# Eight ramp slabs loaded at even distances up to tile 23, x times the norm's factor made in one pass, and mixer tasks behind the ramp dealt out to slab 18

## The diff under test

The ramp slabs are issued before places 2, 5, 8, ... 23 of the load list instead of 2, 6, 9, ... 28, and the ramp's steps take two blocks at a time at first, then one. x times the norm's factor is made for all blocks after tile 17, in four VectorE instructions; ScalarE then applies both scale and shift, where VectorE applied the scale block by block. The low parts of the first three quarters of h are made after the loop over tiles, not inside it. Mixer tasks 11 to 18 of the first layer stand behind other slabs.

```diff
-    late = {8: range(5), 9: (5,), 10: (6, 7), 11: (8,), 12: (9,), 13: (10, 11), 14: (12,), 15: (13, 14), 16: (15,),
-            17: (16, 17)}
-    return (n,) if l or n > 17 else late.get(n, ())
+    late = {8: range(5), 9: (5,), 10: (6, 7), 11: (8,), 12: (9,), 13: (10,), 14: (11, 12), 15: (13,), 16: (14, 15),
+            17: (16,), 18: (17, 18)}
+    return (n,) if l or n > 18 else late.get(n, ())
...
-RAMP_AT = [2, 6, 9, 13, 17, 21, 24, 28]
+RAMP_AT = [2, 5, 8, 11, 14, 17, 20, 23]
-RAMP_STEPS = [... zip((0, 4, 8, 10, 12, 13, 14, 15), (4, 8, 10, 12, 13, 14, 15, 16))]
+RAMP_STEPS = [... zip((0, 2, 4, 6, 8, 10, 12, 13, 14, 15), (2, 4, 6, 8, 10, 12, 13, 14, 15, 16))]
...
-            def to_h_first(c, shift):
+            def to_h_first(c, gs, shift):
...
-                    act(HF[:, k, :], HF[:, k, :], ACT.Identity, bias=shift[:, k:k + 1]).then_inc(s_hf, 1)
+                    act(HF[:, k, :], HF[:, k, :], ACT.Identity, scale=gs[:, k:k + 1],
+                        bias=shift[:, k:k + 1]).then_inc(s_hf, 1)
...
             for k in range(KT):
                 tile(k)
                 tile(16 + k)
-                if k % 4 == 0 and k:
-                    h_chunk_low(-1, k // 4 - 1)
+                if k == 1:
+                    e.wait_ge(s_rx, 1)
+                    for c in range(4):
+                        q = slice(4 * c, 4 * c + 4)
+                        tt(HF[:, q, :], X[:, q, :], bc(RS[:, :], 4), ALU.mult)
                 for q in RAMP_STEPS:
                     if k == q.stop - 1:
...
                         ended(0, q)
-                        settled(ended(1, q))
-                        if k == 3:
-                            e.wait_ge(s_rx, 1)
-                        for i in range(q.start, q.stop):
-                            scaled(i, gs, True)
+                        ended(1, q).then_inc(s_hs, q.stop - q.start)
+            for c in range(3):
+                h_chunk_low(-1, c)
```

More of the change, by code:

```diff
@@ L81 @@
 RAMP = 8
-RAMP_AT = [2, 6, 9, 13, 17, 21, 24, 28]
+RAMP_AT = [2, 5, 8, 11, 14, 17, 20, 23]
 WIDE = {0, 1, 2, 5, 6, 7, 10, 11, 12}
-RAMP_STEPS = [slice(_a, _b) for _a, _b in zip((0, 4, 8, 10, 12, 13, 14, 15), (4, 8, 10, 12, 13, 14, 15, 16))]
+RAMP_STEPS = [slice(_a, _b) for _a, _b in zip((0, 2, 4, 6, 8, 10, 12, 13, 14, 15), (2, 4, 6, 8, 10, 12, 13, 14, 15, 16))]
 def spread(first, last, n):
@@ L1630, in scalar @@
             for c in range(4):
-                to_h_first(c, MOD[:, SHIFT_A, :])
+                to_h_first(c, MOD[:, SCALE_A, :], MOD[:, SHIFT_A, :])
             high(RAMP)
@@ L1730, in modulation, with scaled @@
                 return MOD[:, 6 * l + piece, :]
-            def scaled(k, gs, first=False):
-                stt((HF if first else SQT)[:, k, :], X[:, k, :], gs[:, k:k + 1], RS[:, :], ALU.mult,
+            def scaled(k, gs):
+                stt(SQT[:, k, :], X[:, k, :], gs[:, k:k + 1], RS[:, :], ALU.mult,
                     ALU.mult).then_inc(s_hs, 1)
@@ L2596, in vector @@
             e.wait_ge(s_cb0, 4)
-            gs, sh = MOD[:, SCALE_A, :], MOD[:, SHIFT_A, :]
             for k in range(KT):
```

## The computation

```python
c_act = jax.nn.silu(c)
for l in range(DEPTH):
    mod = c_act @ w_ada[l] + b_ada[l]              # 2048 x 12288
    shift_a, scale_a, gate_a, shift_m, scale_m, gate_m = ...split(mod, 6)
    h = rms_norm(x, g_pre_mix[l]) * (1.0 + scale_a) + shift_a
    y = token_mixer(h, w_in[l], ...)               # first: proj = h @ w_in
    ...
```

## Baseline

| what | value |
|---|---|
| median of 3 executions | 3144.55 us (3142.89 to 3145.53) |
| the profiled execution's span | 3145.5 us |
| busy over the span: PE, DVE, ACT | 3075.0 us (98%), 2404.3 us (76%), 1529.5 us (49%) |
| chain that ended last: PE, DVE, ACT | 53%, 2%, 1% |
| ramp matmuls `bk<-hf,rampw`: records, busy, idle just before | 256, 65.6 us, 34.3 us |
| VectorE's tiles `raw<-raw,cb` in the whole program: number, mean | 192, 2283 ns |

### Profiler output for the unedited kernel

The page is one execution under the profiler, slowest core; times in us unless marked ns, Lnnn a source line. Parts: engine busy times, 40 slices in busy tenths (PEclk is TensorE's granted clock), DMA queues, the critical chain, the costliest instruction groups (busy, mean ns, idle before and its releaser), DMA issues.

```text
span 3145.5 us, 61783 instructions
## 1 busy us (share of the span) xinstructions
PE 3075.0 (98%) x26577; PEld 2931.5 (93%) x26577; DVE 2404.3 (76%) x2964; ACT 1529.5 (49%) x2232; POOL 0.2 (0%) x4
## 2 busy tenths in 40 slices
PE   5999999999999999999999999999999999999999
PEld 3889999999999988989999999999899999999998
DVE  7898999788888788776887666687688767556764
ACT  2465664343434556666534444445433556434454
POOL 0000000000000000000000000000000000000000
PEclk7999999999999999999999999999999999999999
DMA  9888869999999745665688666895555554654453
GB/s 409 337 301 331 318 254 349 346 334 350 337 339 342 254 163 212 218 225 175 231 298 307 221 223 240 283 303 202 217 181 189 215 190 158 213 179 159 148 188 121
DMA packets 137025, 791.05 MB, mean 251 GB/s; under 512 B 20081, under 2 KB 38641, under 8 KB 46001
## 3 DMA queue, kind: packets, MB, share of 16 engines
q1 hardware_dynamic: 119714, 769.33, 67.2%
q10 hardware_dynamic: 17040, 17.76, 1.6%
HBM read 769.28 MB, written 17.76 MB: 250 GB/s over the span
## 4 chain that ended last, share of the span: by engine, by line
PE 53%; DVE 2%; ACT 1%; issue 0%; ACTq 0%; DVEq 0%
PE bk L436 52%; DVE wl L1649 1%; PE bk L440 0%; ACT wh L949 0%; DVE pr L1649 0%; DVE Hst L1649 0%; DVE xl L1649 0%; DVE ss L1649 0%; DVE qa L1657 0%; DVE p L1649 0%; DVE X L1649 0%; DVE raw L1657 0%; ACT ln L949 0%; DVE hg L1657 0%; ACT rsy L949 0%
## 5 line engine op out<-in xcount | busy, mean ns | idle before, releaser
L1649 DVE TENSOR_TENSOR wl<-raw,wh 128x2048 fp32r<-128x2048 f32 (+1 forms) x481 | 1092.5, 2271 | 321.1 <-ACT wh L949 318.1
L436 PE MATMUL bk<-HX,wh 128*128 128x256 f32 (+1 forms) x8058 | 1105.8, 294 | 1.8 <-ACT wh L949 1.6
L949 ACT ACTIVATE wh<-raw 128x2048 fp32r<-128x2048 f32 x477 | 911.8, 1912 | 351.1 <-PE bk L436 322.7
L436 PEld LDWEIGHTS bk<-HX,wh 128*128 128x128 f32 x8058 | 1022.2, 188 | 53.4 <-ACT wh L949 2.4
L436 PE MATMUL bk<-HX,wl 128*128 128x256 f32 x4560 | 569.0, 277 | 5.2 <-DVE wl L1649 5.2
L436 PEld LDWEIGHTS bk<-HX,wl 128*128 128x128 f32 x4560 | 542.3, 188 | 7.1 <-DVE wl L1649 7.0
L436 PE MATMUL bk<-hb,wh 128*128 128x256 f32 (+1 forms) x3916 | 488.0, 282 | 0.1
L436 PEld LDWEIGHTS bk<-hb,wh 128*128 128x128 f32 x3916 | 468.2, 188 | 8.2 <-issue 0.3
L1657 DVE SCALAR_TENSOR_TENSOR raw<-raw,cb 128x2048 f32<-128x2048 f32 x192 | 437.5, 2283 | 14.8 <-DMA raw<-in_w_ada 14.7
L436 PE MATMUL bk<-hb,wl 128*128 128x256 f32 x2048 | 253.8, 276 | 0.0
L436 PEld LDWEIGHTS bk<-hb,wl 128*128 128x128 f32 x2048 | 242.5, 188 | 0.0
(11 more groups left out here) (313 smaller groups left out, 2584.1 us busy)
## 6 DMA issues: line engine op xcount, KB each, us to landing
raw<-in_w_ada SPq DMA_DIRECT2D x192, 1024.0 KB, 6.9
raw<-in_w_up SPq DMA_DIRECT2D x128, 1024.0 KB, 6.5
raw<-in_w_down SPq DMA_DIRECT2D x128, 1024.0 KB, 5.7
raw<-in_w_in SPq DMA_DIRECT2D x66, 1024.0 KB, 5.3
raw<-in_kv_w SPq DMA_DIRECT2D x33, 1024.0 KB, 4.9
raw<-in_w_out SPq DMA_DIRECT2D x32, 1024.0 KB, 5.4
raw<-in_s_w_in SPq DMA_DIRECT2D x32, 1024.0 KB, 4.9
raw<-in_fox_w_in SPq DMA_DIRECT2D x32, 1024.0 KB, 4.8
```

Of the source, the lines that this page charges most:

```text
L436: return e.matmul(o_, l_, r_, start=start, stop=stop, skip_group_check=True)
L949: return e.activation(o_, i_, f, **kw)
L1649: return e.tensor_tensor(o_, a_, b_, op)
```

## Forecast, written ahead of the run

Transfers bound the ramp, TensorE the rest. Of 4 us at the ramp's end 1 to 1.5 us stay; with most of slab 13's 1.9 us wait, about 3.5 us in all: 3141.0 us, between 3136.0 and 3145.0 us.

## Timing with the edit

The kernel needs nearly the same time, 0.21% more.

| | before | changed |
|---|---|---|
| median of 11 executions, us | 3144.47 (3141.47 to 3147.14) | 3150.57 (3148.86 to 3152.36) |
| ratio to before | | 1.0021, 95% interval 1.0012 to 1.0030 |
| span of the profiled execution, us | 3145.5 | 3147.9 |

The kernel became slower by 6.1 us. The spans lie only 2.4 us apart because the profiled execution of before was a long one: the changed kernel's span is 1.8 us under that execution's time (3149.66 us), and 3145.5 + 1.8 = 3147.3 us lies above all eleven executions of before in the table.

A forecast was written before the change was run, and what follows sets the result against it.

The forecast's parts named there:

- The ramp's end: End of the ramp: TensorE would finish at about 117.2 us, 4 us earlier, with eight matmuls behind the last block.
- The term of 0.8 us for VectorE's scaling: Last block of h in the ramp: VectorE no longer scales each block, taking 0.8 us off that block's path.
- The lead given back to VectorE: Behind the ramp: most of TensorE's 4 us becomes longer waits for low parts from busy VectorE, leaving 1 to 1.5 us.
- the first low part was forecast 0.7 us earlier: First split slab: its low part, begun at 119.64 us before, would start perhaps 0.7 us earlier.
- The new deal: Slab 13: it loses a mixer task, so TensorE's 1.9 us wait for `e` should mostly go.
- The way to a slower kernel: Ramp's last blocks: pauses lower TensorE's clock, eight matmuls take 7.6 us, lead gone: 3147 us; slower by over 0.2%: 0.06.
- The rest shifts with TensorE: Rest of the program: it follows TensorE and shifts with it, so about 3.5 us are gained in all.

## Looking back

### Why the prediction was wrong

**The ramp's end, right.** It was forecast at 117.2 us, 4 us earlier, because all eight slabs have joined by block 11 and only eight matmuls are due behind the last block. TensorE ended it at 117.07 us. The term of 0.8 us for VectorE's scaling held too: ScalarE finished the last block at 113.29 us, 0.9 us earlier than before. Some of the 4 us was chance: the last 136 records of the old ramp took 32.37 us in one execution and 31.31 us in another, which puts its end at 121.25 or 120.2 us. From 90 to 95 us TensorE's granted clock was 0.55 in the first and 0.74 in the second.

**The lead given back to VectorE, right in size, and a little more so, but not in place.** The forecast left 1 to 1.5 us of TensorE's 4 us and put the rest into longer waits for low parts. By slab 13, the sixth split one, TensorE leads by 1.2 us against the profile of before, and by 0.1 us against the kernel with the old ramp and the new deal (153.64 against 153.77 us). But the waits for low parts hardly grew (2.0 us for 1.8 us from 110 to 330 us). Most of what was lost is a wait of 1.38 us for a task's maxima (`sm`, on VectorE) and one of 0.65 us for a high part from ScalarE, both new. VectorE is busy for 36.5 of the 38 us from 115 to 153 us, and its own lead is what is left: the first low part was forecast 0.7 us earlier and begins at 118.42 us, 1.2 us earlier than in the profile of before, but only 0.15 us earlier than in that other kernel (118.57 us); the same `sm` comes at 136.56 us, and at 136.71 us in that other kernel. With the ramp changed and the old deal kept, the kernel took 3143.53 us, ratio 0.9998 (0.9989 to 1.0006): the ramp half of the change is worth nothing that the times can show.

**The new deal, wrong, and this is the step that failed.** The prediction took from the new deal of mixer tasks only that slab 13 loses a task, so that a wait of 1.9 us for `e` (a VectorE result) goes, and booked about 2 us of gain. It did not look at where the tasks land; what that costs was put at nothing without a reason. The new deal alone, on the old ramp, made the kernel slower: 3151.27 us, ratio 1.0019 (1.0011 to 1.0028), against 3150.57 us, ratio 1.0021, for the whole change. So the deal brings the whole loss, and its main cause is shown in two of the moves: task 14 now stands beside task 15, and task 17 beside task 18, with no slab between them. TensorE's part of the later task waits for a maximum that VectorE makes as the last piece of the earlier task's work. Before, a slab's multiplication of about 6 us hid that chain. In the changed kernel TensorE waits 2.04 and 3.30 us between tasks 14 and 15, where before had 0.36 us, and the work behind the waits then takes 3.3 us longer; between tasks 17 and 18 it waits 1.08 us. With task 14 alone moved the kernel took 3.3 us more than with the old deal; with task 17 alone moved, its ratio to before was 1.0011 (1.0002 to 1.0020), 2.8 us by the medians of that session. Even the booked gain was not there: with task 11 alone moved, the 1.9 us wait went, but waits of about 1 us each for two other VectorE results (`sm` and `dd`) came, and TensorE's time from slab 13 to near the end of w_in was 173.7 us against 173.5 us.

**The way to a slower kernel, named in the wrong place.** The prediction feared that TensorE's clock falls in the ramp's last blocks. There it was granted in full, at 2.4 GHz (1.00 from 100 to 120 us). It fell behind the new waits instead, at the end of the first: the windows of the changed kernel show 0.81 from 187 to 190 us, with TensorE idle for 2.04 us until 188.81 us, and 0.50, that is 1.2 GHz, from 190 to 198 us (columns: stretch; length, busy us of PE, PEld, DVE, ACT, POOL; PEclk, DMA share, GB/s):

```profile
187.00:190.00 3.00, 1.19 (x3) 1.01 (x4) 1.75 (x2) 1.18 (x3) 0.00 (x0) 0.81 0.91 333
190.00:193.70 3.70, 0.44 (x3) 0.14 (x1) 3.04 (x10) 0.78 (x4) 0.00 (x0) 0.50 0.98 401
193.70:196.00 2.30, 2.26 (x11) 2.29 (x12) 1.30 (x5) 2.30 (x11) 0.00 (x0) 0.50 0.38 153
196.00:198.00 2.00, 2.00 (x11) 2.00 (x11) 1.97 (x3) 2.00 (x8) 0.00 (x0) 0.50 0.00 0
```

The work behind the waits took 3.3 us longer than the same instructions at full clock with the old deal (task 14's `qm,km` 1.63 for 0.92, task 15's transposes `ta` 1.51 for 0.82 and `tv` 0.63 for 0.38, the next slab's high part `HX,wh` 5.70 for 4.02 us). That the clock did it shows in the kernel with the new deal on the old ramp: there `qm,km` still ran at 1.00 (187 to 190 us) behind a wait of 2.25 us and took 0.92 us, and `ta` at 0.50 took 1.51 us. The Trainium skill, "TensorE: Matmul & The Clock Gate", Part 1, says that the array runs at half its clock by default and that activity releases it; the rows agree, 0.50 behind the wait, and with TensorE busy again 0.82 from 198 to 201 us and 1.00 from 201 to 204 us.

**The rest shifts with TensorE, right.** The difference is 5.5 us at the end of the first layer's slabs of w_in and 5.6 us at 1624 us.

The range, 3136.0 to 3145.0 us, held the kernel that has the ramp alone (3143.53 us) and not the one that has the deal as well.

Open: the three moves were each tried alone on the changed ramp only, and the medians of the kernel before differ by 2.4 us between the two sessions of these runs, which used different chips. That two moves cost about the same when made alone rests on one trace each (3.6 and 4.0 us) and on intervals nearly 6 us wide. Made together they do not share the loss alike (waits of 2.04 and 3.30 us at tasks 14 and 15, 1.08 us at 17 and 18), and no run holds the clock apart from the waits.

### What to carry to other kernels

Before a task is moved between large matmul groups, follow its chain over the other engines, and keep one whole group between a task that feeds VectorE and the next task that needs VectorE's answer: here putting two such tasks side by side cost 3.6 and 4.0 us of TensorE's time in two cases and 0.2 us in a third, though the tasks did the same work. When a change has two parts, cost each by where its instructions land in every engine's list, not by the wait that one of them removes. A lead for the busiest engine is worth only what the next busiest one leaves of it: 3.1 us at the ramp's end, against another kernel with the old ramp, were 0.1 us five slabs later.

### What the runs showed of the hardware that was not expected

The same wait can cost the clock or not. With tasks 11 and 17 moved, and 14 not, TensorE waited 2.03 us for `sm` at 207 us and went on at full clock; with task 17 alone moved it waited 2.03 us at the same place and the clock fell. The wait and the window behind it of the first (a line of the timeline, then one of the windows):

```profile
207.15 0.85 PE L440 MATMUL bk<-cst,ta 128*128 128x128 f32 x6 [2.03 <-DVE sm L1655]
...
207.00:210.00 3.00, 2.85 (x25) 2.88 (x26) 0.66 (x5) 2.96 (x13) 0.00 (x0) 1.00 1.01 426
```

and of the second:

```profile
207.17 1.12 PE L440 MATMUL bk<-cst,ta 128*128 128x128 f32 x6 [2.03 <-DVE sm L1655]
...
207.00:210.00 3.00, 2.83 (x15) 2.86 (x16) 0.66 (x4) 2.94 (x13) 0.00 (x0) 0.60 0.97 382
```

In 207 to 210 us TensorE got through 25 records at 1.00 and 15 at 0.60; the slab's `HX,wh` took 4.01 us in the one and 5.21 us in the other. So a wait of 2.03 us carried an extra of about 1.2 us on the slab behind it, beyond its own length, in one trace and none in the other. The two kernels differ in task 11's place as well, and each has one trace, so whether chance decides is not shown.
